# Two gate buffers, later retention steps, and pooled rows first in the second mixer

## The edit

Three things are altered. A gate now has one of two buffers in turn, the second placed where `logw` was, and its last two steps (the larger of two values, the last Exp) are put into the program behind the next piece's clamp and weight conversion; the last gate's are done in piece `psb` 0, and GpSimd's product for `rg` moves with them. The retention steps `ret_scores`, `ret_out` and `ret_var` stand one piece later. In the second mixer, at k = 11, ScalarE and VectorE do the pooled rows first, then the normed rows, then the rounding and the rest of row group 0, and only then the next gate's sigmoid.

```diff
@@ -185,6 +185,7 @@
         gates = place("gates", [P, 2, KT, T], F32)
         zs = place("zs", [P, 2, CAUSAL], F32, htok_at)
         soft = place("soft", [P, 2, CAUSAL], F32, htok_at + 2 * CAUSAL * 4)
+        logw_at = at[0]
         logw = place("logw", [P, 2, CAUSAL], F32)
         wts = place("wts", [P, 2, CAUSAL], F32)
         rs = place("rs", [P, CAUSAL], F32)
@@ -194,7 +195,7 @@
         rest_lo = place("rest_lo", [P, 2, CAUSAL], F32R, htok_at)
         rsq = place("rsq", [P, 2, T], F32)
         rrstd = place("rrstd", [P, T], F32)
-        gtmp = place("gtmp", [P, 2, T], F32)
+        gtmp = (place("gtmp", [P, 2, T], F32), place("gtmp_odd", [P, 2, T], F32, logw_at))
 
         squares_at += 2 * 2 * T * 4
         squares = place("squares", [P, D], F32, squares_at)
@@ -322,7 +323,12 @@
 
             return 4 + 2 * t + c
 
-        GATES = {"rg": 0, "ga": 4, "gb": 8}
+        GATES = {"rg": 0, "ga": 4, "gb": 8, "psb": 12}
+        GATE_OUT = [None] * 4 + [(0, i) for i in range(4)] + [(1, i) for i in range(4)]
+
+        def gate_at(kind, i):
+
+            return GATES[kind] + i
 
         def stages(k):
 
@@ -333,7 +339,7 @@
                         todo.append((name, p))
             if k in (18, 19):
                 todo.append(("rotate", k - 18))
-            for name, at_piece in (("ret_var", 25), ("ret_out", 23), ("ret_scores", 21)):
+            for name, at_piece in (("ret_var", 26), ("ret_out", 24), ("ret_scores", 22)):
                 for h in range(RET_H):
                     if k == at_piece + 2 * h:
                         todo.append((name, h))
@@ -1009,15 +1015,21 @@
                     if k < MIX_PIECES - 1:
                         convert(piece + AHEAD)
                     gate = Place(GATES.get(kind, 0) + i, (L, 12))
+                    if kind in ("rg", "ga", "gb") and gate_at(kind, i) or (kind, i) == ("psb", 0):
+
+                        done = gate_at(kind, i) - 1
+                        g = GATE_OUT[done]
+                        z = gtmp[done % 2][:, :, :]
+                        act.wait_ge(gate_max, Place(done, (L, 12)).count(1))
+                        o = z if g is None else gates[:, g[0], 2 * g[1]:2 * g[1] + 2, :]
+                        act.activation(o, z, ACT.Exp, scale=-1.0).then_inc(gate_sig, 1)
                     if kind in ("rg", "ga", "gb"):
 
+                        z = gtmp[gate_at(kind, i) % 2][:, :, :]
                         act.wait_ge(gate_clamped, gate.count(1))
-                        act.activation(gtmp[:, :, :], gtmp[:, :, :], ACT.Exp, scale=-1.0).then_inc(gate_exp, 1)
+                        act.activation(z, z, ACT.Exp, scale=-1.0).then_inc(gate_exp, 1)
                         act.wait_ge(gate_exp, gate.count(1))
-                        act.activation(gtmp[:, :, :], gtmp[:, :, :], ACT.Ln, bias=1.0).then_inc(gate_soft, 1)
-                        act.wait_ge(gate_max, gate.count(1))
-                        o = gtmp[:, :, :] if kind == "rg" else gates[:, kind == "gb", 2 * i:2 * i + 2, :]
-                        act.activation(o, gtmp[:, :, :], ACT.Exp, scale=-1.0).then_inc(gate_sig, 1)
+                        act.activation(z, z, ACT.Ln, bias=1.0).then_inc(gate_soft, 1)
                     if k == 20 and L == 1:
                         act.wait_ge(lb_step, 1)
                         act.activation(hcol[:, LB_EXP, :], hcol[:, LB_EXP, :], ACT.Exp).then_inc(lb_step, 1)
@@ -1119,6 +1131,20 @@
                     s = slice(2 * m * b, 2 * m * b + m)
                     last = act.activation(st[s, :, 2 * m * b + m:2 * m * (b + 1)], o[s, :, m * b:m * (b + 1)], ACT.Copy)
                 last.then_inc(placed_act, 1)
+
+            def scale_rows(r):
+
+                act.wait_ge(o_mean, r + 1)
+                v = o_scale[:, 2 * r:2 * r + 2, :]
+                act.activation(v, ps[:, 4 + r, :].rearrange("p (h t) -> p h t", h=2), ACT.Ln, scale=T / P,
+                               bias=rms_eps[:, 0:1]).then_inc(o_log, 1)
+                act.wait_ge(o_log, r + 1)
+                act.activation(v, v, ACT.Exp, scale=-0.5).then_inc(o_rstd, 1)
+
+            def round_rows(r):
+
+                act.wait_ge(o_gated, r + 1)
+                act.activation(yT[:, 2 + 2 * r:4 + 2 * r, 0:T], ho[:, 2 * r:2 * r + 2, :], ACT.Copy).then_inc(o_hi, 1)
 
             for k in range(MIX2_PIECES):
                 kind, i = mixer2_piece(k)
@@ -1160,20 +1186,14 @@
                 if k == 10:
                     put(CROSS)
                 if k == 11:
-                    for r in range(DIAGS):
-
-                        act.wait_ge(o_mean, r + 1)
-                        v = o_scale[:, 2 * r:2 * r + 2, :]
-                        act.activation(v, ps[:, 4 + r, :].rearrange("p (h t) -> p h t", h=2), ACT.Ln, scale=T / P,
-                                       bias=rms_eps[:, 0:1]).then_inc(o_log, 1)
-                        act.wait_ge(o_log, r + 1)
-                        act.activation(v, v, ACT.Exp, scale=-0.5).then_inc(o_rstd, 1)
-
                     act.wait_ge(pool_full, 1)
                     act.wait_ge(cols_in, 64)
                     for b in range(2):
                         act.activation(yT[:, b, 0:T], ps[:, 7, b * T:(b + 1) * T], ACT.Copy,
                                        scale=hcol[:, PSCALE, b:b + 1]).then_inc(pool_hi, 1)
+                    for r in range(DIAGS):
+                        scale_rows(r)
+                    round_rows(0)
                 if kind in ("q", "g"):
                     silu(i + (DIAGS if kind == "g" else 0))
                     if kind == "g":
@@ -1184,10 +1204,9 @@
                     carry_keys(3)
                 if k == 8:
                     carry_keys(5)
-                for r in {11: (0,), 12: (1, 2)}.get(k, ()):
-                    act.wait_ge(o_gated, r + 1)
-                    act.activation(yT[:, 2 + 2 * r:4 + 2 * r, 0:T], ho[:, 2 * r:2 * r + 2, :],
-                                   ACT.Copy).then_inc(o_hi, 1)
+                if k == 12:
+                    round_rows(1)
+                    round_rows(2)
             mlp(Place(6), Place(5), Place(2), Place(first + MIX2_PIECES), Place(use0 + MIX2_USES), False)
             for t, c in BY_TILE:
                 square_sum(Place(7), Place(3), t, c)
@@ -1244,11 +1263,12 @@
                         pool.tensor_tensor(lbs[2], hcol[:, LB_P, :], hcol[:, LB_P, :], ALU.subtract).then_inc(lb_step, 1)
                         pool.wait_ge(lb_step, 5)
                         pool.tensor_scalar(lbs[3], lbs[2], -1.0, 1.0, ALU.mult, ALU.add).then_inc(lb_step, 1)
-                    if kind == "rg":
-
-                        pool.wait_ge(gate_sig, Place(GATES[kind] + i, (L, 12)).count(1))
-                        g = gr[:, 2 * i:2 * i + 2, :]
-                        pool.tensor_tensor(g, g, gtmp[:, :, :], ALU.mult).then_inc(gate_done, 1)
+                    done = gate_at(kind, i) - 1 if kind in GATES else -1
+                    if 0 <= done < RET_H:
+
+                        pool.wait_ge(gate_sig, Place(done, (L, 12)).count(1))
+                        g = gr[:, 2 * done:2 * done + 2, :]
+                        pool.tensor_tensor(g, g, gtmp[done % 2][:, :, :], ALU.mult).then_inc(gate_done, 1)
                     for name, i in stages(k):
                         pair = Place(i, (L, SB_H // 2))
                         if name == "ret_out":
@@ -1490,6 +1510,18 @@
                         dve.wait_ge(ret_hi, head.count(1))
                         split_lo(retT[:, 2 * i:2 * i + 2, T:2 * T], retT[:, 2 * i:2 * i + 2, 0:T], y).then_inc(ret_lo, 1)
 
+                def gate_in(n):
+
+                    g = GATE_OUT[n]
+                    return gr[:, 2 * n:2 * n + 2, :] if g is None else gates[:, g[0], 2 * g[1]:2 * g[1] + 2, :]
+
+                def gate_larger(n):
+
+                    z = gtmp[n % 2][:, :, :]
+                    dve.wait_ge(gate_soft, Place(n, (L, 12)).count(1))
+                    dve.scalar_tensor_tensor(out=z, in0=gate_in(n), scalar=-1.0, in1=z, op0=ALU.mult,
+                                             op1=ALU.max).then_inc(gate_max, 1)
+
                 for k in range(MIX_PIECES):
                     kind, i = mixer_piece(k)
                     piece = Place(k, (L, LAYER_PIECES))
@@ -1525,46 +1557,46 @@
                     elif kind in ("psb", "pret"):
 
                         if kind == "psb" and i == 0:
-                            dve.wait_ge(gate_sig, Place(11, (L, 12)).count(1))
+                            gate_larger(11)
+                            dve.wait_ge(gate_sig, Place(10, (L, 12)).count(1))
                         elif kind == "psb" or i == 0:
                             dve.wait_ge(branch_b, Place((i - 1) % 4, (L, 4)).count(1))
                         else:
                             dve.wait_ge(merged_lo, Place(i - 1, (L, 4)).count(1))
-                        add_cross(use, gtmp[:, :, :])
+                        if kind == "psb" and i == 3:
```

(48 more changed lines are left out.)

## The program it belongs to

```python
def first_block(x, w_in, p_ret, p_sb, w_out, w_up, w_down, g_mix, g_mlp, g_final):
    for l in range(DEPTH):                      # DEPTH = 2
        h = rmsnorm(x, g_mix[l])
        proj = jnp.matmul(h, w_in[l]).astype(jnp.float32)
        q_r, k_r, v_r, g_r, q_s, k_s, v_s, gate_a, gate_b = jnp.split(proj, splits, axis=-1)
        ...
        ret = retention(q_r, k_r, v_r.reshape(B, S, RET_HEADS, RET_V_DIM), log_gamma)
        ret = head_group_norm(ret).reshape(B, S, RET_V) * jax.nn.silu(g_r)
        sb = stick_breaking(...)
        branch_a = jnp.matmul(ret.astype(dt), p_ret[l]).astype(jnp.float32)
        branch_b = jnp.matmul(sb.astype(dt), p_sb[l]).astype(jnp.float32)
        merged = jax.nn.sigmoid(gate_a) * branch_a + jax.nn.sigmoid(gate_b) * branch_b
        x = x + jnp.matmul(merged.astype(dt), w_out[l]).astype(dt)
        h = rmsnorm(x, g_mlp[l])
        up = jnp.square(jax.nn.relu(jnp.matmul(h, w_up[l])))
        x = x + jnp.matmul(up, w_down[l]).astype(dt)
    return rmsnorm(x, g_final)

def second_block(x, ...):                       # one layer
    h = rms_norm(x, norm_mix_g[l])
    u = h @ w_in[l]
    u_pool, q_raw, f_raw, i_raw, g_raw = jnp.split(u, splits, axis=-1)
    y_pool = pool_mixer(u_pool, pool_w[l], pool_scale[l])
    y_hgrn = hgrn2_mixer(q_raw, f_raw, i_raw, g_raw, lower_bounds[l], hgrn_norm_g[l])
    x = x + jnp.concatenate([y_pool, y_hgrn], axis=-1) @ w_out[l]
    ...
```

## The kernel as it stood

| what | value |
|---|---|
| median of three executions | 1252.86 us |
| the profiled execution, its own time | 1253.64 us |
| its span in the profile | 1251.9 us |
| PE busy | 1215.4 us (97%) |
| PEld busy | 1062.8 us (85%) |
| DVE busy | 881.7 us (70%) |
| ACT busy | 630.4 us (50%) |
| POOL busy | 52.8 us (4%) |
| mean share of the DMA queue with the weights | 54.2% |

### Profiler output for the unedited kernel

How to read it: one execution, slowest core, us unless ns; L and a number is a source line. 1 busy time by engine, 2 the same in 40 slices (tenths; PEclk the granted TensorE clock), 3 DMA queues, 4 the chain that set the end, 5 groups by cost and what they waited for, 6 DMA issues and landing times.

```text
span 1251.9 us, 17060 instructions
## 1 busy us (share of the span) xinstructions
PE 1215.4 (97%) x6810; PEld 1062.8 (85%) x6810; DVE 881.7 (70%) x1040; ACT 630.4 (50%) x823; POOL 52.8 (4%) x70
## 2 busy tenths in 40 slices
PE   5999999999999999999999999999989999999997
PEld 4888888888888887888888888888879997988886
DVE  5577778787666676677777877666677756766665
ACT  4454567645344344555577445443458356443442
POOL 1000110001000000000310001000010000100000
PEclk9999999999999999999999999999999999999999
DMA  6854554555655546654554555555645334655552
GB/s 223 277 152 153 168 150 154 173 197 171 200 187 185 198 169 229 179 159 152 163 168 157 181 178 193 188 182 199 211 141 194 102 103 133 195 182 195 200 181 105
DMA packets 163082, 219.85 MB, mean 176 GB/s; under 512 B 5712, under 2 KB 134224, under 8 KB 163024
## 3 DMA queue, kind: packets, MB, share of 16 engines
q1 hardware_dynamic: 163024, 219.04, 54.2%
HBM read 217.98 MB, written 1.05 MB: 175 GB/s over the span
## 4 chain that ended last, share of the span: by engine, by line
PE 57%; issue 19%; DVE 13%; ACT 5%; DMA 3%; POOL 2%; SPq 0%; DVEq 0%; POOLq 0%; ACTq 0%
PE ps L491 56%; DVE w_lo L1297 6%; DMA raw<-in_w_in_dram 2%; DVE gtmp L1566 1%; ACT w_hi L882 1%; DVE gates L1309 1%; DMA raw<-in_w_down_dram 1%; DVE gtmp L1561 1%; ACT gates L1020 1%; DMA decay_c<-in_decay_dram 1%; POOL retqkv L1264 1%; PE ps L526 1%; POOL gr L1251 1%; ACT junk L896 0%; DVE retT L1489 0%
## 5 line engine op out<-in xcount | busy, mean ns | idle before, releaser
L1297 DVE TENSOR_TENSOR w_lo<-raw,w_hi 128x1024 fp32r<-128x1024 f32 x402 | 477.5, 1231 | 95.1 <-ACT w_hi L882 94.7
L882 ACT ACTIVATE w_hi<-raw 128x1024 fp32r<-128x1024 f32 x402 | 402.5, 1052 | 190.0 <-DMA raw<-in_w_up_dram 123.7
L491 PE MATMUL ps<-hT,w_hi 128*128 128x512 f32 (+1 forms) x1952 | 424.9, 364 | 3.6 <-DVE hT L1303 3.3
L491 PEld LDWEIGHTS ps<-hT,w_hi 128*128 128x128 f32 x1952 | 338.5, 189 | 59.0 <-DVE hT L1303 3.7
L491 PE MATMUL ps<-w_hi,uT 128*128 128x512 f32 x768 | 244.5, 390 | 0.4 <-DVE uT L1303 0.3
L491 PE MATMUL ps<-hT,w_lo 128*128 128x256 f32 x1696 | 239.6, 283 | 0.0
L491 PEld LDWEIGHTS ps<-hT,w_lo 128*128 128x128 f32 x1696 | 225.1, 191 | 7.0
L888 ACT ACTIVATE carry<-ps 128x512 f32<-128x512 f32 x114 | 67.7, 593 | 232.9 <-PE ps L491 232.9
L491 PEld LDWEIGHTS ps<-w_hi,uT 128*128 128x128 f32 x768 | 144.4, 188 | 30.6 <-DVE uT L1303 1.4
L491 PE MATMUL ps<-w_lo,uT 128*128 128x512 f32 x384 | 149.9, 390 | 0.0
L491 PE MATMUL ps<-w_hi,hT 128*128 128x512 f32 (+1 forms) x480 | 142.4, 375 | 6.5 <-DVE w_lo L1297 5.2
(11 more groups left out here) (185 smaller groups left out, 919.9 us busy)
## 6 DMA issues: line engine op xcount, KB each, us to landing
raw<-in_w_in_dram SPq DMA_DIRECT2D x77, 1024.0 KB, 5.6
raw<-in_w_up_dram SPq DMA_DIRECT2D x48, 1024.0 KB, 5.3
raw<-in_w_down_dram SPq DMA_DIRECT2D x48, 1024.0 KB, 4.9
raw<-in_w_out_dram SPq DMA_DIRECT2D x12, 1024.0 KB, 5.0
raw<-in_p_sb_dram SPq DMA_DIRECT2D x8, 1024.0 KB, 5.0
raw<-in_p_ret_dram SPq DMA_DIRECT2D x8, 1024.0 KB, 5.0
xs<-in_x_dram SPq DMA_DIRECT2D x2, 512.0 KB, 7.3
gain<-in_g_mix_dram SPq DMA_DIRECT2D x2, 512.0 KB, 7.0
```

What stands on the lines that cost most here:

```text
L491: return pe.matmul(o, lhsT, rhs, start=start, stop=stop)
L882: act.activation(w_hi[:, s, half], raw[:, s, half], ACT.Copy).then_inc(hi_ready, 1)
L1297: last = dve.tensor_tensor(w_lo[:, s, half], raw[:, s, half], w_hi[:, s, half].bitcast(F32), ALU.subtract)
```

## A guess before measuring

The prediction took TensorE, busy 97% of the span, to bound the kernel. Its terms, -2.1 - 2.1 - 2.6 - 1.7 + 0.5 = -8.0 us, gave 1245.0 us, with 1242.0 to 1249.5 as the range.

## Timing with the edit

About level: a run takes 0.4% less time than it did.

The changed kernel takes 1246.66 us (median of 20 executions, 1244.74 to 1251.32) where the kernel before takes 1251.59 us in its 20 executions: ratio 0.996, 95% interval 0.9952 to 0.9968, so 4.0 to 6.0 us less. The forecast was 8.0 us less, counted from the 1252.86 us of the first three executions.

What follows compares the result with a forecast made beforehand.

Steps and rivals of the forecast that it cites:

- Most of the second gate buffer lies off the path: Gate stage: TensorE stays busy while VectorE and ScalarE wait for each other, so most of what the buffer removes saves nothing.
- Retention's scores one piece later save the rotation wait, 2.1 us: Retention scores behind the last rotation: one piece later the rotated heads are long ready; minus 2.1 us over both layers.
- The first `psb` addition comes early, 2.1 us: Third `psb` product: ScalarE's carry starts at about 232, not 234.37, ending the wait for the first addition; minus 2.1 us.
- The first output product of the second mixer waits no more, 2.6 us: End of second mixer: first rows ready at about 1040, before TensorE ends piece 12; minus 2.6 us.
- The low clock behind that gap goes too, 1.7 us: Behind the second mixer's gap: granted clock of 0.81, 0.50 and 0.83 in three windows should stay away; minus 1.7 us.
- A new wait of 0.5 us: Third output piece, second mixer: TensorE arrives over 4 us earlier, the next gate's chain starts no earlier; plus 0.5 us.
- The strongest way to a slower kernel: Deferred gate steps make weight conversions late, half a microsecond for each of 24 gates: about 1257 us; slower by over 0.5%: 0.04.

## Afterwards

### Why the forecast had the right side and too large a size

The kernel became faster by 4.9 us (4.0 to 6.0), since TensorE, which is busy 97% of the span, lost two of its waits: the one at the end of the second mixer (with that part's new order put in alone the ratio was 0.9967) and the one for the first `psb` addition (the gate stages of both layers together, each from the last `wts` product to the first `retT` product, went from 195.8 to 193.4 us). A third wait, for the rotated heads of the retention, was booked as saved and was not: it only changed its name.

The forecast was 1245.0 us (1242.0 to 1249.5) and the time is 1246.66 us. The error of the gain is larger than these two show: forecast were 8.0 us, measured 4.9 us. The rest is luck: the forecast counted from 1252.86 us, the median of three executions, where the kernel before takes 1251.59 us in twenty. The gain of 0.4% also lies within the 0.5% that the forecast had given a chance of 0.28, against 0.68 for more. Term by term:

- **Most of the second gate buffer lies off the path: held.** VectorE and ScalarE used to wait for each other in every gate, and TensorE was busy all the same. What the buffers gave was 3.7 us of gate stage when they were put in alone (195.8 to 192.0), and 2.8 us of it lie at the `psb` pieces, not in the gates.

- **"Retention's scores one piece later save the rotation wait, 2.1 us": this step failed, and it is the main reason for the missing gain.** The forecast named what TensorE waited for, and did not ask what it would meet next. Right behind the scores stood the products of the gate piece `rg` 2, whose PSUM banks come free by VectorE's addition of `rg` 0 into `gr`, and that stood in VectorE's program behind the same rotation. Taking the scores away showed this second wait: 1.76 us and 1.74 us where the first had been 1.03 and 1.07. The start of the next piece did not move (7.54 us from one piece's first product to the next before, 7.55 us after). Worse, the scores had run inside the wait at no cost, and now take 0.57 us in each layer. So 2.1 us were booked as gained, and 1.1 us were lost. With the retention steps put back at their old pieces and all else as changed, the gate stages took 192.1 us in place of 193.4. With the retention steps one piece later and VectorE's half of the second rotation moved behind that addition, both waits went: the kernel took 1243.07 us, ratio 0.9921, and its gate stages 189.3 us. That is 2.8 us less than the 192.1 us with the steps at their old pieces, where this step had booked 2.1. The Trainium skill says in "PSUM — Partial Sum Buffer", section "Engine vs sequencer instructions", that VectorE's queue is strictly first in, first out; the trace agrees, as the addition had its carry ready at 151.45 and was begun only at 157.91, behind the rotation that stood ahead of it in the program.

- **"The first `psb` addition comes early, 2.1 us": right, and a little too small.** ScalarE's carry ahead of that addition moved from 234.37 to 229.44 us. From the first `psb` product to the third piece's first, layer 0 took 12.40 us before (224.72 to 237.12) and 11.56 us after (223.68 to 235.24). The 11.56 us hold a retention product of 0.25 us that stood ahead of the first piece before: so 1.1 us is saved there, where the profile's idle time had shown 0.92. Layer 1 had 1.2 us there and 0.5 us more at its first `psb` product (0.76 us from the retention's product to it before, 0.25 with the buffers alone). Together 2.8 us. Either part cures it by itself: with the retention steps shifted alone, or the gate buffers alone, the wait is gone. So with both parts in, its gain comes only once.

- **"The first output product of the second mixer waits no more, 2.6 us": right.** That product needs the pooled rows and the first normed rows in `yT`, which VectorE and ScalarE now finish ahead of the next gate. From the `pmix` product (the pooled rows' product by `pool_w`) to the first product with `yT` TensorE takes 9.18 us, where it took 11.96 us: 2.8 us less.

- **"The low clock behind that gap goes too, 1.7 us": right in size, but not sure in a single execution.** In the profile before, the granted clock fell to 0.50 of full speed, that is to 1.2 GHz from 2.4, behind the gap of 2.61 us, and cost 1.6 us. With the retention shift alone the gap was the same and the clock behind it stayed at 1.00. With the gate buffers alone it fell again. Two executions of three had it, and none of the five with the new order. The mean granted clocks of the timed executions say what it is worth on the average: 0.9968 in 60 executions of three kernels with the old order in the second mixer, 0.9984 in 46 executions of four kernels with the new one. Over 1250 us the difference is about 2 us. That is an estimate from clocks recorded to 0.001, and rather too high, as a low clock costs nothing where TensorE would wait anyway. The Trainium skill, in "TensorE: Matmul & The Clock Gate", Part 1, section "What's actually happening", says of a kernel's start that the number of matmuls at the low clock varies between runs of the same kernel; the traces here show the like behind a gap in mid-kernel, with 0.50 in two kernels and 1.00 in the third.

- **"A new wait of 0.5 us": half of what came.** TensorE waits 0.48 us for `htok` at 1054.04. From the first product with `yT` to the last transpose it takes 26.2 us with the new order and 25.2 us with the old order at full clock, so 1.0 us was given back.

Summed with what the traces show: +1.1 (scores in the open), -2.8 (`psb`), -0.7 (what is left of the gate stages' 2.4, gaps of about 0.3 us and less), -2.8 (`yT`), +1.0 (new waits), and up to -1.6 (clock). That is -4.2 us without the low clock and -5.8 us with it; the timed gain is 4.9 us, with 4.0 to 6.0 as its interval. With the 2 us of the mean clocks it would be -6.2 us, a little outside; that figure is rather too high, as said, but what makes the difference isn't shown.

The strongest way to a slower kernel, late weight conversions, did not show: no wait of TensorE for `w_lo` appears after the first 21 us of the kernel.

### What to carry to other kernels

When an instruction waits, look at what its engine does next and at what that will wait for, before the wait's length is booked as a gain: if the next work is released by the same engine's queue a little later, the wait only changes its name, and work that ran inside it comes into the open. The cure was here in the order of the releasing engine: the short instruction that frees the bank (0.68 us) belongs ahead of the long ones (1.2 us each) that nobody needs yet. And where two parts of a change remove the same wait, only one of them earns; putting in each alone, and taking each out of the whole, shows which one costs.

### What the runs showed that was not expected

A gap of 2.61 us in TensorE's work, the same to the hundredth in three kernels, was followed by a clock of 0.50 in two of them and by full speed in the third. The third kernel, with the retention steps alone one piece later, had its low clock about 75 us before that gap instead (0.62 in a window of 4 us), behind a wait of 1.9 us. The low clock behind the short gaps at the start of the second mixer behaves alike: TensorE waits 1.7 us there in all eight traces, and a window of 4 us in the stretch behind it stands at 0.58 in the changed kernel's profile while the same kernel's second profile has none under 0.97 there. The window of the first:

```profile
932.00:936.00 4.00, 3.73 (x19) 3.73 (x20) 4.00 (x5) 3.35 (x4) 0.00 (x0) 0.58 0.00 0
```

The wait for `hq` in that mixer varies too: 0.67 us and 1.09 us in the two profiles of the changed kernel, 1.98 us in the kernel before, and 2.68 us in the one with the rotation behind the addition. And the last one's span is only 2.4 us shorter than the changed kernel's (1241.9 to 1244.3), though its gate stages take 4.1 us less: 1.1 us are lost before the last `wts` product of layer 0, and 0.5 us between the start of the second mixer and the `pmix` product, where the order is the same in both.

So one profile of a kernel may hold a microsecond or two of clock or of such a wait that the next does not, and a difference of that size between two spans is no effect of a change before a second trace, or the clocks and times of many executions, show it.
